# A Strassen gate stage with rearranged entry and exit, and its cache copies issued in the output stage

### Which function is being tuned?

```python
h = x @ w_in + b_in          # q, k, v, z_a ... z_b, g_a, g_b
...
ya = oa.reshape(n, l, A_WIDTH) * jax.nn.silu(za)
yb = ob.reshape(n, l, B_WIDTH) * jax.nn.silu(zb)
m = jax.nn.sigmoid(ga) * (ya @ w_br_a) + jax.nn.sigmoid(gb) * (yb @ w_br_b)
h = (DN_ALPHA * x + m @ w_out).astype(jnp.float32)
...                          # layer norm of h
kv = jnp.concatenate([cache, jnp.stack([k, v], axis=2)], axis=1)
states.append(kv[:, -cb:])   # the shifted caches of the decoding group
```

### What was edited?

Item 0 no longer has the decoding tile: chunk 0's part of it is done in the last item (l = 16), and `samp` follows. The weight sums T7 and T6 of chunk 0 move from the start of the output program into attention, the sums X2 and X6 of x from POOL to DVE, and the raw weights of chunk 1 are loaded in one call as soon as the five sums of chunk 0 are done. The order and the banks of item 0 change. At the exit, `wo` parts 0 and 1 are issued after the last chunk's `yw` instead of before the products of the item before it, and `mT` part 0 one item later. The cache copies left after attention are issued in the output stage, `per` at each of the first token tiles, where `per` is the number left over 12, rounded up.

```diff
--- before.py
+++ after.py
@@ -296,9 +296,10 @@
     put(a0 + 120, 8, op="WG", t=tiles[-1])
     put(G["A"]["p_end"], 4.5, op="XG", t=tiles[-1])
     put(end_p - 4, 2.6, op="GW", t=tiles[-1])
-    put(end_p - 2, 2.6, op="GX5", t=tiles[-1])
-    put(end_p - 3, 6, op="GX2", t=tiles[-1])
-    put(end_p + 2, 2.6, op="GX1", t=tiles[-1])
+    put(end_p - 2, 2.6, op="GX", nm="X5", t=tiles[-1])
+    put(end_p + 1, 2.6, op="GX", nm="X2", t=tiles[-1])
+    put(end_p + 2, 2.6, op="GW2", t=tiles[-1])
+    put(end_p + 4, 2.6, op="GX", nm="X1", t=tiles[-1])
     put(end_p, 8, op="YA", t=tiles[-1])
 
     steps = []
...
@@ -584,11 +585,11 @@
         for l, c in enumerate(chunks):
             pairs = [0] if l == 0 else [1] if l == 16 else [0, 1]
             for p in pairs:
-                items.append(dict(q=len(items), l=l, c=c, p=p, samp=p == 0, fresh=p == pairs[0], last=p == pairs[-1]))
+                items.append(dict(q=len(items), l=l, c=c, p=p, samp=p == 0 and l > 0 or l == 16, fresh=p == pairs[0], last=p == pairs[-1]))
         STD = ["M5", "M2", "M1", "M3", "M4", "M7", "M6", "S", "MA1", "MB1", "MA2", "MB2"]
         STD_BANK = dict(M5=0, M2=1, M1=2, M3=3, M4=4, S=3, MA1=5, MB1=6, MA2=7, MB2=2)
-        HEAD = ["M3", "M4", "M5", "M2", "M1", "MB1", "MB2", "M7", "M6", "S", "MA1", "MA2"]
-        HEAD_BANK = dict(M3=0, M4=1, M5=2, M2=3, M1=4, MB1=6, MB2=7, S=5, MA1=4, MA2=6)
+        HEAD = ["M3", "M4", "M5", "M2", "M1", "MB1", "MB2", "MA1", "MA2", "M7", "M6"]
+        HEAD_BANK = dict(M3=0, M4=1, M5=2, M2=3, M1=4, MB1=6, MB2=7, MA1=5, MA2=4)
         n_full = n_copied = n_sum = n_sig = n_gated = n_m = n_mo = 0
         freed = {}
         for it in items:
@@ -602,7 +603,7 @@
             n_sum += 6
             it["sig"] = {x: n_sig + i for i, x in enumerate(("C12", "C21", "C11", "C22", "SA", "SB"), 1)}
             n_sig += 6 if it["samp"] else 4
-            g_order = ["MB1", "MB2", "S", "MA1", "MA2"] if it["q"] == 0 else ["S", "MA1", "MB1", "MA2", "MB2"]
+            g_order = ["MB1", "MB2", "MA1", "MA2"] if it["q"] == 0 else ["S", "MA1", "MB1", "MA2", "MB2"]
             it["g_order"] = [x for x in g_order if x in order]
             it["gated"] = {x: n_gated + i for i, x in enumerate(it["g_order"], 1)}
             n_gated += len(it["g_order"])
@@ -623,8 +624,9 @@
                 freed[bank[x]] = done[x] if x in done else (gated, it["gated"][x])
         last_p0, last_it = items[-3], items[-1]
         s_items = [it for it in items if it["samp"]]
-        x_rdy = {(0, "X5"): (xd_rdy, 1), (0, "X1"): (xd_rdy, 2), (0, "X7"): (xd_rdy, 3), (0, "X2"): (xq_rdy, 1), (0, "X6"): (xq_rdy, 2),
-                 (1, "X5"): (xd_rdy, 4), (1, "X2"): (xd_rdy, 5), (1, "X1"): (xd_rdy, 6), (1, "X7"): (xd_rdy, 7), (1, "X6"): (xq_rdy, 3)}
+        for i, it in enumerate(s_items):
+            it["s_no"] = i
+        x_rdy = {(p, nm): (xd_rdy, 5 * p + i) for p in range(2) for i, nm in enumerate(("X5", "X2", "X1", "X7", "X6"), 1)}
         RAW = (("A11", 0, 0), ("A22", 4, 1), ("X7", 0, 1), ("X6", 4, 0))
 
         def raw_in(p, nm):
@@ -799,7 +801,7 @@
             n0 = 1024 * it["p"] + (512 if nm[2] == "2" else 0)
             if it["free"].get(nm):
                 e.wait_ge(*it["free"][nm])
-            elif q == 0:
+            elif nm[1] == "B":
                 e.wait_ge(fin_dve, units[-1]["fd"])
             if it["fresh"]:
                 e.wait_ge(yw_in, 16 * (it["l"] + 1))
@@ -817,12 +819,9 @@
         def pe_sample(e, it):
 
             l, b = it["l"], it["bank"]["S"]
-            if it["free"]["S"]:
-                e.wait_ge(*it["free"]["S"])
-            else:
-                e.wait_ge(exped, plan["count"]["u"])
+            e.wait_ge(*it["free"]["S"])
+            if it["s_no"] == 0:
                 e.wait_ge(xs_in, 16)
-                e.wait_ge(y_done, n_y)
                 e.wait_ge(ya1_in[1], 16)
             e.wait_ge(rawB_in, 16 * (l + 1))
             e.wait_ge(yw_in, 16 * (l + 1))
@@ -861,6 +860,8 @@
                     e.wait_ge(o_free, x["no"] - 7)
                 elif b == 0:
                     e.wait_ge(g_sum, n_sum)
+                elif b == 2:
+                    e.wait_ge(gated, last_it["gated"]["S"])
                 elif b >= 4:
                     e.wait_ge(gated, last_it["gated"][("MA1", "MB1", "MA2", "MB2")[b - 4]])
                 for k in range(16):
@@ -987,9 +988,6 @@
         def act_output(e, big):
             for it in items:
                 q, c, b = it["q"], it["c"], it["bank"]
-                for _ in range(0 if not 1 <= it["l"] < 16 else 2 if it["p"] == 0 else 1 + (it["l"] % 3 == 0)):
-                    if big:
-                        bg_copy(e, big.pop(0))
                 for nm, dst, old in (("M5", gB[0], "T1"), ("M2", gA[1], "T2"), ("M1", gA[0], "T1")):
                     e.wait_ge(g_full, it["full"][nm])
                     if q:
@@ -1002,14 +1000,18 @@
                     e.activation(out=v[:], in_=v[:], func=AF.Sigmoid, bias=bfm[:, col + c:col + c + 1]).then_inc(sig_rdy, 1)
                 if it["samp"]:
                     e.wait_ge(g_full, it["full"]["S"])
-                    if it["l"]:
-                        e.wait_ge(gated, s_items[it["l"] - 1]["gated"]["S"])
+                    if it["s_no"]:
+                        e.wait_ge(gated, s_items[it["s_no"] - 1]["gated"]["S"])
                     for j, col in enumerate((12, 28)):
                         cols = slice(128 * j, 128 * j + 128)
                         e.activation(out=sS[:, cols], in_=b["S"][:, cols], func=AF.Sigmoid, bias=bfm[:, col + c:col + c + 1]).then_inc(sig_rdy, 1)
-            for c in big:
-                bg_copy(e, c)
+            per = -(-len(big) // 12)
             for x in out_order():
+                if x["n"] == 0 and x["cg"] == 3 or x["n"] and x["cg"] == 0:
+                    e.wait_ge(o_full, x["no"] + 1)
+                    for _ in range(per):
+                        if big:
+                            bg_copy(e, big.pop(0))
                 if not x["last"]:
                     continue
                 i = x["tile"]
@@ -1111,10 +1113,14 @@
                     e.wait_ge(roped, tiles[-1]["roped"])
                     for nm in ("T1", "D3", "D4"):
                         dve_weights(e, 0, nm)
-                elif op == "GX5":
-                    dve_x(e, 0, "X5")
-                elif op == "GX1":
-                    dve_x(e, 0, "X1")
+                elif op == "GW2":
+                    for nm in ("T7", "T6"):
+                        dve_weights(e, 0, nm)
+                elif op == "GX":
+                    if st["nm"] == "X2":
+                        z_ = t["z"][1]
+                        e.wait_ge(acc_full[z_["bank"]], z_["use"] + 1)
+                    dve_x(e, 0, st["nm"])
                 elif op == "FIN":
                     dve_finish(e, st["un"])
                 elif op == "FINY":
@@ -1241,7 +1247,7 @@
 
             x = xp[p]
             a, b, how = {"X5": ("A11", "X7", ALU.add), "X2": ("X6", "A22", ALU.add), "X1": ("A11", "A22", ALU.add),
-                         "X7": ("A22", "X7", ALU.subtract)}[nm]
+                         "X7": ("A22", "X7", ALU.subtract), "X6": ("A11", "X6", ALU.subtract)}[nm]
             for s_ in (a, b):
                 e.wait_ge(raw_in(p, s_), 16)
             e.tensor_tensor(out=x[nm][:], in0=x[a][:], in1=x[b][:], op=how).then_inc(xd_rdy, 1)
@@ -1270,6 +1276,7 @@
             if ahead:
                 dve_weights(e, l + 1, "D4")
             if q == 0:
+                dve_weights(e, 1, "T1")
                 dve_product(e, it, "MB1", gB[0], "C12")
             e.wait_ge(g_full, full["M7"])
             e.wait_ge(g_sum, sm["E"])
@@ -1281,11 +1288,12 @@
             if ahead:
                 dve_weights(e, l + 1, "T6")
             if q == 0:
+                dve_weights(e, 1, "D3")
                 dve_product(e, it, "MB2", gB[1], "C22")
             if it["samp"]:
                 e.wait_ge(sig_rdy, it["sig"]["SB"])
-                if l:
-                    e.wait_ge(m_rdy, s_items[l - 1]["m"]["S"])
+                if it["s_no"]:
+                    e.wait_ge(m_rdy, s_items[it["s_no"] - 1]["m"]["S"])
                 e.tensor_tensor(out=tS[:], in0=b["S"][:, 256:512], in1=sS[:], op=ALU.mult).then_inc(gated, 1)
             dve_product(e, it, "MA1", gA[0], "C11")
             if q:
@@ -1301,13 +1309,12 @@
             e.tensor_tensor(out=v[:], in0=it["bank"][nm][:], in1=v[:], op=ALU.mult).then_inc(gated, 1)
 
         def dve_output(e):
-            dve_weights(e, 0, "T7")
-            dve_weights(e, 0, "T6")
             dve_x(e, 0, "X7")
+            dve_x(e, 0, "X6")
             for it in items:
                 dve_gates(e, it)
                 if it["q"] == 0:
-                    for nm in ("T1", "D3", "D4", "T7", "T6"):
+                    for nm in ("D4", "T7", "T6"):
                         dve_weights(e, 1, nm)
                     for i in range(3):
                         if n_st[i]:
```

(60 more changed lines are left out.)

### What did one profiled run look like?

One profiled execution on the slowest core, in us unless ns is written; L12 is line 12 of the kernel. 1 busy time (PEld: TensorE's weight loads), 2 busy tenths in 40 slices (PEclk: granted clock), 3 DMA queues, 4 the chain that ended last, 5 costly groups with the idle time before them and its releaser, 6 DMA issues.

```text
span 1959.8 us, 34418 instructions; the slowest of 8 cores (1925.3 to 1959.8 us)
## 1 busy us (share of the span) xinstructions
PE 1827.3 (93%) x11498; PEld 942.5 (48%) x11498; DVE 1041.5 (53%) x1680; ACT 612.1 (31%) x928; POOL 595.1 (30%) x1209
## 2 busy tenths in 40 slices
PE   5899989999999979999996699999999999699997
PEld 1444445556666555555553344454454454244443
DVE  1454545555566535566668554444444443339877
ACT  0343432223554445455555222222222222100000
POOL 3565545653544423223324131221121221100000
PEclk9999999999999989999998899999999999899999
DMA  9998869997897999775714665555554656897722
GB/s 153 152 159 145 139 124 146 171 183 179 148 175 148 176 166 176 151 198 153 181 36 172 148 149 144 150 156 146 140 161 130 172 136 138 189 282 264 256 80 86
DMA packets 83722, 311.56 MB, mean 159 GB/s; under 512 B 22496, under 2 KB 36320, under 8 KB 74464
## 3 DMA queue, kind: packets, MB, share of 16 engines
q0 software_dynamic: 34848, 123.92, 40.2%
q10 hardware_dynamic: 3584, 89.27, 15.5%
q1 hardware_dynamic: 45120, 96.18, 15.1%
HBM read 388.80 MB, written 133.69 MB: 267 GB/s over the span
## 4 chain that ended last, share of the span: by engine, by line
PE 75%; DMA 15%; ACT 3%; issue 3%; DVE 3%; POOL 1%; ACTq 0%; SPq 0%; DVEq 0%; POOLq 0%
PE p_acc L651 24%; PE p_g L791 17%; PE p_o L867 10%; PE p_g L814 8%; PE p_acc L673 6%; DMA cbk<-ck_b 3%; DMA xT<-xt 2%; DMA rawb<-wch 2%; DMA yw<-wch 2%; DMA hs<-xo 2%; DMA w<-w_za 2%; PE p_g L832 1%; PE p_st L714 1%; PE p_tr L700 1%; DMA biasQ<-bias_b 1%
## 5 line engine op out<-in xcount | busy, mean ns | idle before, releaser
L651 PE MATMUL p_acc<-w,xT 128*128 128x512 bf16 (+1 forms) x2800 | 632.7, 373 | 31.5 <-DMA w<-w_b2kv 16.8
L651 PEld LDWEIGHTS p_acc<-w,xT 128*128 128x128 bf16 x2800 | 260.9, 98 | 300.9 <-issue 70.2
L867 PE MATMUL p_o<-wo,mT 128*128 128x512 bf16 x1088 | 236.8, 381 | 2.9 <-DVE hs L1327 2.9
L956 ACT ACTIVATE PT<-p_st 128x1024 bf16<-128x1024 f32 x165 | 168.1, 1019 | 184.9 <-PE p_st L714 110.1
L673 PE MATMUL p_acc<-xT,w 128*128 128x256 bf16 x1536 | 186.5, 277 | 0.0
L1089 DVE TENSOR_TENSOR PT<-PT,maskt 128x1024 bf16<-128x1024 bf16 x165 | 119.1, 722 | 119.8 <-ACT PT L956 118.3
L791 PE MATMUL p_g<-xx,ct 128*128 128x512 bf16 x768 | 177.5, 381 | 5.2 <-DVE xx L1247 4.6
L1496 POOL TENSOR_TENSOR mo<-ga_t,gb_t 128x512 bf16<-128x512 f32 x64 | 83.0, 1299 | 296.8 <-DVE gb_t L1301 295.5
L867 PEld LDWEIGHTS p_o<-wo,mT 128*128 128x128 bf16 x1088 | 106.8, 98 | 132.8 <-issue 5.7
L673 PEld LDWEIGHTS p_acc<-xT,w 128*128 128x128 bf16 x1536 | 147.5, 99 | 28.9 <-issue 10.0
L791 PE MATMUL p_g<-xa,cd 128*128 128x512 bf16 x512 | 121.2, 391 | 9.2 <-DVE cd L1238 9.2
(11 more groups left out here) (159 smaller groups left out, 2522.1 us busy)
## 6 DMA issues: line engine op xcount, KB each, us to landing
sst_b<-cache_b ACTq DMA_DIRECT2D x64, 1020.0 KB, 7.5
xT<-xt POOLq DMA_DIRECT2D x73, 512.0 KB, 11.4
hs<-xo SPq DMA_DIRECT2D x17, 1024.0 KB, 10.1
cbk<-ck_b POOLq DMA_DIRECT2D x16, 1024.0 KB, 11.4
y<-hs SPq DMA_DIRECT2D x16, 1024.0 KB, 6.7
sst_b<-cache_b ACTq DMA_DIRECT2D x16, 1008.0 KB, 7.7
xs<-xT SPq DMA_DIRECT2D x17, 512.0 KB, 9.1
xT<-xs SPq DMA_DIRECT2D x17, 512.0 KB, 9.1
```

The costliest lines, as they stand in the source:

```text
L651: mm = e.matmul(p_acc[st["bank"]][:, 0:st["w"]], lhsT=xT[n % 4][:, k, :], rhs=wslot[st["slot"]][:, k, 0:st["w"]], start=(k == 0), stop=(k ...
L867: mm = e.matmul(po[b][:], lhsT=mT[n % 2][:, k, tl * 128:(tl + 1) * 128], rhs=wo[cg][:, k, :], start=(k == 0), stop=(k == 15))
L956: e.activation(out=PT[st["u"] % 2][:], in_=p_st[:], func=AF.Exp, scale=SCALE).then_inc(exped, 1)
```

### What were the times without the change?

| | value |
|---|---|
| median time | 1960.31 us (1959.96 to 2022.93, 3 runs) |
| the profiled execution's own time | 1961.53 us |
| span of its slowest core (core 3); all cores | 1959.8 us; 1925.3 to 1959.8 us |
| PE, DVE, ACT, POOL busy over the span | 93%, 53%, 31%, 30% |
| gate stage proper, 1117 to 1644 us: PE busy | 527.0 of 527.0 us |
| same stretch: DMA share, GB/s | 0.55, 145 |
| entry, 1098 to 1117 us: PE busy | 9.8 of 19.0 us |
| exit, 1644 to 1708 us: PE busy | 44.6 of 64.0 us |
| moved by DMA over the span; HBM read and written | 311.56 MB; 388.80 and 133.69 MB |
| 1740 to 1765 us: DMA share, GB/s | 0.98, 371 |

### What happened to the run time?

The kernel now needs 12.5% more time.

The kernel became slower: 2205.87 us (median of 4 runs, 2203.37 to 2209.38) against 1960.84 us, a ratio of 1.125 with a 95% interval of 1.123 to 1.128. That is 245 us more; 2014 us had been forecast.

A forecast was written before the change was run, and what follows sets the result against it. The prediction took DMA time in the output stage as the bound once the copies move there: 1960 us minus 25 gained at entry and exit, plus 54 of excess DMA demand, plus 25 for slower transfers and waits, 2014 us, range 1960 to 2100.

The forecast's parts named there:

- The gain at entry and exit, 25 us: At the gate stage's two ends, removing PE's waits of 16.9 us for yw and 9.2 us for weight sums keeps about 25 us.
- Issuing cache copies there costs nothing that the path shows: In the gate stage TensorE is busy in all of 527 us, so cache copies issued there add no visible time.
- Direction: Whole kernel: slower, 2014 us against 1960; chances 0.62 slower by over 2%, 0.32 within 2%, 0.06 faster by over 2%.
- 1960 - 25 + 54 = 1989 us, if the copies move at the rate of the gate stage: Output stage: copies' 156 us plus its own 150 us of DMA time make 306 us, 54 us more than the stage.
- The addition of 25 us for slower transfers: Output stage: copies read and write DRAM beside loads and stores on eight cores; 25 us estimated, including waits for mT and hs.
- The idle DMA time: Output stage: 150 of 252 us of DMA time is used; copies fill the rest, and only the 54 us excess is charged.
- The strongest way to the other side: Output stage: copies fill idle DMA time without delaying loads, faster than 3 us per MB; only the 25 us gain remains, about 1935 us.

### Why was the prediction wrong?

The main cause of the result: 52 MB of copies from DRAM to DRAM now run in the output stage, where they and the stage's own loads and stores need more DRAM traffic than the eight cores get together, about 330 GB/s for each core. With the copies put back into the gate stage and all else as changed the kernel took 1947.48 us against 1971.37 us for the kernel before on the same chip, 1.2% faster; with half of them there, 2068.9 us; with all of them in the output stage, writing the same bytes but reading nothing from DRAM, 2034.61 us; with all of them as changed, 2205.87 us (on another chip, where the kernel before took 1960.84 us).

- **The gain at entry and exit, 25 us.** About right in size: alone it was worth 24 us (interval 9 to 37 us). The parts were not as counted, so part of this is luck. On the profiled cores waits of 42.1 us left: the two that were counted, 16.9 us for yw and 9.2 us for the weight sums, and two that were not, 11.4 us for DVE at the end of attention and 4.6 us for a sum of x. With the copies in the gate stage waits of 19.5 us came in their place, 8.2 us for the first wo and 11.3 us for yw in three stops, and the wait for the residual sum in hs grew from 2.9 to 9.2 us. That leaves 16 us, close to the 16.6 us between the two spans (1959.8 and 1943.2 us, on different chips). On one and the same chip the mean span of the eight cores, over all runs, fell by 17 us as well, from 1945.6 to 1928.9 us; the 24 us are the slowest core's.
- **"Issuing cache copies there costs nothing that the path shows".** It cost some 13 us. From its first weight-sum product to the first output product the gate stage takes 656 us on average over the cores before, 629 us with the rearranged entry and exit alone, and 616 us when the copies are out of it too; the waits for yw are then 2 us at most on any core.
- **Direction.** Right: the copies are the loss, and it is larger than the gain. Their place cost 268 us, where 54 + 25 = 79 us had been forecast.
- **The step that failed: "1960 - 25 + 54 = 1989 us, if the copies move at the rate of the gate stage".** The price of 3 us per MB, 156 us in all, was mis-sized: in the output stage the copies took 277 us of all DMA engines, 5.3 us per MB, and their place cost the kernel 5.1 us per MB (4.8 with half of them). With 159 us for SP's queue that is 436 us of DMA time where 306 us had been counted. The rate of the gate stage was read where DRAM was not full. There 71.0 MB were moved from 1117 to 1600 us, 44.8 MB of it copies that count twice and 18.5 MB weights that are read as f32 and written as bf16, which makes 278 GB/s of DRAM traffic at a DMA share of 0.55. The output stage had 252 us, in which 48 MB moved at shares of 0.85 and 0.45. That looks like room for 102 us of DMA time, but the copies bring 105 MB of DRAM traffic on top. In the changed kernel it was 96.1 + 52.3 = 148.4 MB after 1700 us, which at 326 GB/s takes 455 us.
- **The addition of 25 us for slower transfers.** The mechanism was named, all eight cores reading and writing DRAM at once, but it was treated as a correction. It was the main term. The page of before showed the difference: 388.80 MB read and 133.69 MB written, against 311.56 MB moved. The runs show 326 to 334 GB/s of DRAM traffic on the slowest core over hundreds of microseconds with all eight cores at it. The Trainium skill, "HBM Reference", section "Specifications (TRN2)", gives about 716 GB/s for a pair of cores, about 358 GB/s for each; over these long stretches the runs come near that and stay below it.
- **The idle DMA time was counted as free.** It was not: half of the copies cost nearly half of the loss. While copies are queued, SP's queue gets one packet for each of theirs, about 7 KB for 32 KB, and SP issues in program order: the first store of `y` landed after 165.9 us, the load of `hs` waited for it and the next `mT` waited behind both. The stage nearly stands while the copies run, and runs at its own pace when they are over. But this order is the smaller part: issuing the copies evenly over the whole stage, which gave SP's queue 6.01 in place of 1.58 MB from 1750 to 1800 us, gained 32 us (2174.23 us), and cutting them into packets of 8 to 11 KB as well gained nothing clear (2170.82 us). The traffic is the large part.
- **The strongest way to the other side**, copies hidden in idle DMA time at 1935 us, did not come. Nearest to that time is the kernel with the copies left where they were.

What stays open is whether the limit is one that cores share or one of each core's path to DRAM. That the DMA engines themselves are not the limit is shown by the 2.4 us per MB of a lightly loaded moment, and by the 3.0 us per MB of the gate stage. For a shared limit speaks the kernel before, from 1740 to 1765 us: four cores moved 367 to 391 GB/s, mostly loads and stores of SP's queue, while the other four moved 199 to 229 GB/s, 296 GB/s on average. So a single core can go above 330 GB/s while others are below it. But no run let one core copy alone, and the price of a read and of a write was not measured apart.

### What carries over to other kernels?

Price a transfer by its DRAM traffic, once for each side that is DRAM and in the type that it has there, and sum it over all cores; the busy share of DMA engines tells how long packets lasted, not how much room is left. Before work is moved from a stage bound by compute to one bound by loads, divide the traffic of the stage after the move by the highest rate of DRAM traffic that the trace shows: it must come out below the time of the stage. One core's rate in a short window is too kind a figure, as other cores may be below it at that moment (371 GB/s on one core here, 296 GB/s on average over all). Background copies belong where the compute engine is busy with data that is already in SBUF: here they cost some 13 us there, and 268 us more in the stage that waits for loads.

### What did the runs show of the hardware?

Beside large adds of POOL, DVE instructions with both inputs in SBUF took about ten times as long. This is the timeline of POOL and then of DVE in the kernel before, at the end of attention (start, us):

```profile
1049.19 9.17 POOL L1470 TENSOR_TENSOR xx<-xx,xa 128x4096 bf16<-128x4096 bf16 x1 [11.19 <-DMA xx<-xs]
1058.31 8.36 POOL L1470 TENSOR_TENSOR xx<-xa,xx 128x4096 bf16<-128x4096 bf16 x1
```

```profile
1041.70 0.68 DVE L1203 TENSOR_TENSOR nsum<-nsum,dsum 128x512 f32<-128x512 f32 x1
1042.69 0.69 DVE L1217 TENSOR_TENSOR ytile<-nsum,zTA 128x512 bf16<-128x512 f32 x1 [0.31 <-DVE nsum L1203]
...
1052.36 6.55 DVE L1203 TENSOR_TENSOR nsum<-nsum,dsum 128x512 f32<-128x512 f32 x1
1059.15 8.07 DVE L1217 TENSOR_TENSOR accD<-nsum,zTA 128x512 bf16<-128x512 f32 x1 [0.24 <-DVE nsum L1203]
```

The same two DVE instructions take 0.68 and 0.69 us at 1042 us, and 6.55 and 8.07 us while POOL adds. Each ends some 0.6 us after the end of POOL's add (1058.36 and 1066.67 us), so they look held until it is over rather than slowed. The rearranged kernel makes these sums on DVE in 2.28 us each, where POOL took 9.17 and 8.36 us, and the wait of 11.4 us of PE for DVE is gone. A third such add of POOL, later in the same trace, leaves DVE alone:

```profile
1122.55 7.95 POOL L1470 TENSOR_TENSOR xx<-xa,xx 128x4096 bf16<-128x4096 bf16 x1 [17.50 <-DVE xx L1247]
```

```profile
1124.89 0.69 DVE L1276 TENSOR_TENSOR ga_t<-ga_t,p_g 128x512 f32<-128x512 f32 x1
```

Here DVE's instructions take 0.68 and 0.69 us as ever, and one of their inputs, `p_g`, is in PSUM, the memory that TensorE writes its products to, and not in SBUF, the on-chip memory of the tiles. The Trainium skill, "GPSIMD Engine Reference", section "Specifications", says that POOL shares its interfaces to SBUF with VectorE, with contention for DVE instructions in a 2-port mode or with two SBUF inputs. The slowed instructions have two SBUF inputs, and the trace agrees.

With 32 packets per copy ScalarE issued five copies in 3.0 us throughout. In the run that read nothing from DRAM, with 128 or 126 packets per copy, it was held for 17 to 33 us at every five from about the tenth copy on. This fits a limit on the packets that are under way, but no run varied that alone.

TensorE's clock followed its waits: in the changed kernel the granted clock is 0.50 in the 140 us from 1860 us on, in which PE did nothing (1.2 GHz, the lower of its two levels), and the output products took 392 ns on average in place of 381 ns, 11 us in all (248.1 against 236.8 us).
